# The prefix convolution of the values: from whole-tile passes on GpSimd to fused taps on VectorE

### What does this kernel compute?

```python
CONV_W = 4
xc = jnp.concatenate([conv_prefix.astype(qkv.dtype), qkv], axis=1)
...
conv = sum(xcf[:, tap:tap + l] * cw[tap] for tap in range(CONV_W))
conv = jax.nn.silu(conv)
q, k, v = jnp.split(conv, 3, axis=-1)
...
o, s_new = _gated_delta_chunked(q, k, v, g, beta, s0.astype(F32))
```

### What was edited?

The values' convolution leaves GpSimd, where each tap was a product into `cv_tap` and a sum over both 128-channel blocks. VectorE does it instead as it does that of the keys: one fused operation (`scalar_tensor_tensor`) per tap and block, eight in a step. The list gets one entry per tap, a slot apart, except in step 0, where all four stand in one slot.

```diff
@@ prefix_order
                 if g == "vB":
-                    later.setdefault(max(slot + 1, CONV_V_FROM), []).append(("conv_v", m, 0))
+                    for n in range(CONV):
+                        later.setdefault(max(slot + 1, CONV_V_FROM) + (0 if m == 0 else n), []).append(("conv_v", m, n))
@@ prefix_states, semaphores
-("conv_v", 7)
+("conv_v", 8)
@@ VectorE
+            def conv_values(s, tap):
+                if tap == 0:
+                    need(dve, "kv_in", s, kv_turn("vB", s))
+                    free(dve, "kvc_ready", s)
+
+                    free(dve, "halo_ready", s)
+                    staged_read(dve, "cv", s)
+                else:
+                    need(dve, "conv_v", s, 2 * tap)
+                for n in range(2, 4):
+                    src, out = kv[:, n, tap:tap + TOKENS], cv[:, n, :]
+                    wk = convw[:, 2 + n, tap:tap + 1]
+                    done(ts(out, src, wk, None, M) if tap == 0 else stt(out, src, wk, out, M, A), "conv_v")
@@ GpSimd
-            def conv(s):
-                need(pool, "kv_in", s, kv_turn("vB", s))
-                free(pool, "kvc_ready", s)
-                free(pool, "halo_ready", s)
-                staged_read(pool, "cv", s)
-                out = cv[:, 2:4, :]
-                for tap in range(CONV):
-
-                    pool.wait_ge(S["conv_v"][0], S["conv_v"][1] * s + max(0, 2 * tap - 1)) if s or tap else None
-                    done(tt(cv_tap[:, :, :] if tap else out, kv[:, 2:4, tap:tap + TOKENS],
-                            over(convw[:, 4:6, tap], TOKENS), M), "conv_v")
-                    if tap:
-                        need(pool, "conv_v", s, 2 * tap)
-                        done(tt(out, out, cv_tap[:, :, :], A), "conv_v")
```

More of the change, by code:

```diff
@@ L1499, in prefix_states @@
             ("kv_ps", 2), ("f_ps", 2), ("i_ps", 1), ("att_ps", 2), ("keys_in", 1), ("values_in", 2), ("ls_high", 1), ("ls_low", 1), ("suffix_ps", 1), ("total_ps", 1), ("kv_in", 2), ("f_in", 2),
-            ("a_in", 1), ("vC_ready", 2), ("halo_ready", 1), ("conv_k", 8), ("conv_v", 7),
+            ("a_in", 1), ("vC_ready", 2), ("halo_ready", 1), ("conv_k", 8), ("conv_v", 8),
             ("tanh_ready", 2), ("kvc_ready", 2), ("lab_steps", 3), ("ls_ready", 1), ("gates_ready", 2),
@@ L2421, in _ @@
                     join(s) if k else None
-                elif name in ("split", "conv", "couple", "square", "close", "C"):
-                    {"split": split, "conv": conv, "couple": turned_couplings, "square": squared, "close": closed,
+                elif name in ("split", "conv", "conv_v", "couple", "square", "close", "C"):
+                    {"split": split, "conv": conv, "conv_v": conv_values, "couple": turned_couplings, "square": squared, "close": closed,
                      "C": chain_state}[name](s, k)
@@ L2480, in _ @@
             for name, s, k in ORDER:
-                if name == "conv_v":
-                    conv(s)
-                elif name == "sums":
+                if name == "sums":
                     column_factors(s)
```

### What does the profiler show before the change?

The page is one execution under the profiler, slowest core; times in us unless marked ns, Lnnn a source line. Parts: engine busy times, 40 slices in busy tenths (PEclk is TensorE's granted clock), DMA queues, the critical chain, the costliest instruction groups (busy, mean ns, idle before and its releaser), DMA issues. The chain is left out here.

```text
span 1237.2 us, 44557 instructions; the slowest of 8 cores (1224.3 to 1237.2 us)
## 1 busy us (share of the span) xinstructions
PE 1088.2 (88%) x19954; PEld 976.1 (79%) x19954; DVE 639.3 (52%) x1473; ACT 467.6 (38%) x994; POOL 251.0 (20%) x260
## 2 busy tenths in 40 slices
PE   2698998999999999999999999699977574798877
PEld 2688898889999999999999999678866564567644
DVE  3755676566464464564644510435138535747445
ACT  3535435543444344334443220422153321616422
POOL 0242244133131241221312100010105311200210
PEclk8899999999999999999999999899976556699879
DMA  7422212211302112112022116461000001835441
GB/s 179 139 70 88 54 38 87 88 37 37 87 4 87 53 38 87 29 62 54 36 87 54 42 44 180 117 202 51 5 23 4 6 15 55 298 128 160 159 112 70
DMA packets 77224, 97.84 MB, mean 79 GB/s; under 512 B 13211, under 2 KB 65113, under 8 KB 76898
## 3 DMA queue, kind: packets, MB, share of 16 engines
q1 hardware_dynamic: 73226, 89.61, 24.4%
q0 software_dynamic: 2464, 4.99, 1.1%
q10 hardware_dynamic: 1344, 0.38, 0.1%
HBM read 80.05 MB, written 15.48 MB: 77 GB/s over the span
## 5 line engine op out<-in xcount | busy, mean ns | idle before, releaser
L1746 PE MATMUL p_pj<-p_x_high,p_w_high 128*128 128x256 f32 x672 | 199.7, 297 | 22.3 <-DVE p_w_low L2192 22.1
L1746 PE MATMUL p_pj<-p_w_high,p_x_high 128*128 128x256 f32 (+1 forms) x672 | 197.2, 293 | 2.9 <-DVE p_w_low L2192 2.8
L1746 PE MATMUL p_pj<-p_w_low,p_x_high 128*128 128x256 f32 (+1 forms) x672 | 190.4, 283 | 0.0
L1746 PE MATMUL p_pj<-p_w_high,p_x_low 128*128 128x256 f32 (+1 forms) x672 | 190.3, 283 | 0.0
L1746 PE MATMUL p_pj<-p_x_high,p_w_low 128*128 128x256 f32 x672 | 190.3, 283 | 0.0
L1746 PE MATMUL p_pj<-p_x_low,p_w_high 128*128 128x256 f32 x672 | 190.1, 283 | 0.0
L1746 PEld LDWEIGHTS p_pj<-p_x_high,p_w_high 128*128 128x128 f32 x672 | 128.3, 191 | 26.0 <-issue 22.2
L1746 PEld LDWEIGHTS p_pj<-p_w_high,p_x_high 128*128 128x128 f32 x672 | 127.5, 190 | 6.4 <-DVE p_w_low L2192 2.2
L1746 PEld LDWEIGHTS p_pj<-p_x_low,p_w_high 128*128 128x128 f32 x672 | 128.3, 191 | 0.6 <-issue 0.3
L1746 PEld LDWEIGHTS p_pj<-p_x_high,p_w_low 128*128 128x128 f32 x672 | 128.2, 191 | 0.0
L1746 PEld LDWEIGHTS p_pj<-p_w_low,p_x_high 128*128 128x128 f32 x672 | 127.7, 190 | 0.1
(11 more groups left out here) (676 smaller groups left out, 2360.6 us busy)
## 6 DMA issues: line engine op xcount, KB each, us to landing
p_x_raw<-in_x_fm SPq DMA_DIRECT2D x32, 512.0 KB, 5.8
p_x_rows<-in_x_rows SPq DMA_DIRECT2D x16, 1024.0 KB
work<-in_w_in SPq DMA_DIRECT2D x6, 1024.0 KB, 11.5
work<-in_w_in SPq DMA_DIRECT2D x12, 512.0 KB, 8.3
att_rows<-p_rows SPq DMA_DIRECT2D x20, 256.0 KB, 4.1
wo<-in_w_out SPq DMA_DIRECT2D x6, 512.0 KB, 5.8
c_kT<-att_rows SPq DMA_DIRECT2D x10, 256.0 KB, 4.8
p_rows<-in_w_in SPq DMA_DIRECT2D x8, 256.0 KB, 5.8
```

Source lines behind the costliest of these rows:

```text
L1746: last = mm(out, lhs[a], rhs[b], start=start and n == 0, stop=stop and n == 2)
```

### How fast was the old version?

| | |
|---|---|
| time, median of 3 runs | 1244.25 us (1242.3 to 1246.43) |
| the profiled execution | 1239.01 us, span 1237.2 us (slowest core; the others 1224.3 to 1235.0) |
| TensorE busy | 1088.2 us (88%) |
| VectorE busy | 639.3 us (52%) |
| ScalarE busy | 467.6 us (38%) |
| GpSimd busy | 251.0 us (20%) |
| GpSimd, taps `p_cv_tap<-p_kv,p_convw` (L2449) | 42 in 49.7 us, 1183 ns each |
| GpSimd, sums `work<-work,p_cv_tap` (L2453) | 42 in 56.5 us, 1345 ns each |
| GpSimd's convolution of the values in step 0 | from 35.44 to 44.36 us |

### Did it help?

The kernel needs nearly the same time, 0.39% less.

| | before | after |
|---|---|---|
| time, median | 1246.15 us (20 runs) | 1240.06 us (20 runs) |
| ratio, after to before | | 0.9961, 95% interval 0.9944 to 0.9978 |
| profiled execution | 1239.01 us, span 1237.2 us (core 2) | 1243.37 us, span 1241.6 us (core 4) |
| VectorE busy | 639.3 us | 660.0 us |
| GpSimd busy | 251.0 us | 129.6 us |

The kernel became faster by 0.22 to 0.56%, about 4.9 us by the ratio. The medians are taken over all 20 runs, the ratio over the fast ones alone, without those in which cores of one half of the chip ran at a lower clock; so it isn't the quotient of the medians. The two profiled executions stand the other way round, because each is one execution of its slowest core: the cores of one execution lie 13 us (before) and 21 us (after) apart. Their spans say nothing; where the same row stands in both traces says much.

The account below looks back on a forecast made before the run. TensorE was taken to decide nearly everything, movable only where it waits for VectorE: step 0 and, a little, the narrow steps. 1244.25 - 2.7 + 0.9 - 0.7 = 1241.75 us; forecast 1241.7, within 1237.5 and 1246.5 us 8 times in 10.

Parts of the forecast that it names:

- Without it they take about 3.4 us, 3.3 us are spent on the taps.: Step 0, VectorE: without GpSimd's convolution 6.1 us come free, 3.3 go to value taps; row at 54.02 us about 2.8 sooner.
- TensorE's four waits for the low parts, 2.8 us in all, were to go.: Step 0, TensorE: four waits of 0.65 to 0.74 us go; the 6.94 us wait ends about as much sooner as its chain.
- The narrow steps, 0.9 us charged and 0.7 given back.: Up to 300 us: taps cost 0.3 us in three steps; VectorE operations no longer stretched by GpSimd return 0.7 us.
- The wide steps, in which TensorE is busy throughout, were not to move.: From 300 to 500 us: neither 49.62 us less on GpSimd nor more on VectorE can move the end.
- The strongest way to the other side,: Taps ahead of transposes cost 0.8 us in five or six narrow steps, 4.5 us; step 0's gain eaten on ScalarE: 1248 us.

Follow-up runs that it names:

- the memsets: The changed kernel with sixteen GpSimd memsets of 128x512 in step 0, in place of the spare products; the eight low parts took 3.31 us, no kernel time given.

### Why was the prediction right, and where its steps missed?

**The main cause.** In step 0 GpSimd's convolution ran beside the eight operations with which VectorE makes the low parts of the weights. Both engines read two tensors in SBUF for it, and VectorE's eight took 9.54 us instead of 3.31. With the convolution gone from GpSimd, 6.2 us are won, 3.3 are spent on the taps, and the row on which the rest of step 0 hangs comes 2.95 us sooner (16.57 instead of 19.52 us after the first values are taken). The prediction had 2.8 us for this. It was shown in both directions: with the values of step 0 alone moved to VectorE that distance is 16.57 us, with those of all the other steps moved and step 0 not it is 19.52, and spare products on GpSimd in the changed kernel stretch the same eight operations to 8.83 us. In the time of the kernel the proof is weaker. The mean over the cores fell by 2.7 us (1.6 to either side) and, measured again, by 3.3 us (1.7) with step 0 alone moved, and by 0.2 us (1.5) with all but step 0 moved; the ratio with step 0 alone moved was 0.9995 (0.9973 to 1.0016) and 0.9971 (0.9943 to 0.9999).

**"Without it they take about 3.4 us, 3.3 us are spent on the taps."** Without GpSimd's convolution the eight low parts of the weights were to take 3.4 us, and the new value taps 3.3. Right: 3.31 and 3.32.

**TensorE's four waits for the low parts, 2.8 us in all, were to go.** This step missed. They went, but a wait of 1.21 us for the keys came, since the taps stand ahead of them in VectorE's order, and the wait for the suffix sum grew from 6.94 to 8.35 us: 9.7 us of waiting before, 9.6 after. Nor do the four waits lie behind the row of VectorE on which the rest of step 0 hangs (`p_dtb`, at 54.02 us), as the prediction has it: they end between 40.8 and 44.7 us. The step did no harm to the sum, as the suffix sum is released by VectorE and ScalarE and not by TensorE's arrival; it starts 2.79 us sooner.

**The narrow steps, 0.9 us charged and 0.7 given back.** For the steps up to 300 us the prediction charged the taps that land where VectorE is closely packed, and gave something back for the operations that GpSimd no longer stretches. The traces can't tell the balance of 0.2 us from nothing. Steps 2 to 5 lie 42.3 to 42.8 us apart in both kernels, each within 0.15 us of the one before the change. Step 1 takes 0.37 and, measured again, 0.48 us more after the change; where its values stay on GpSimd it takes 0.22 and 0.10 more, so 0.15 to 0.4 us of it may belong to the taps. From step 1 to 5 the changed kernel loses 0.6 us to the kernel before, and so does the kernel with step 0 alone moved, in which VectorE has no value taps in these steps. VectorE had room: between 60 and 860 us its low parts of x went from 784 to 688 ns each (43.9 to 38.5 us), the diagonals from 13.4 to 7.1 us and the late weights from 8.3 to 5.9 us, 14.1 us of relief in these three against 43 us of taps (3.3 us in each of 13 steps), and from 60 to 300 us no wait of TensorE is put down to any of them.

**The wide steps, in which TensorE is busy throughout, were not to move.** Right: steps 7 to 13 lie 50.0 us apart before and 50.0 to 50.1 after, TensorE busy for 199.98 of 200 us before and 200.00 after. The prediction reads 49.62 us as the work that GpSimd loses there; that is all it did, and it loses 33.8 of it.

**The strongest way to the other side,** a loss of 0.8 us in each narrow step through taps ahead of the transposes, didn't come: TensorE waits for those transposes 4.9 us in five waits before and after, from 60 to 300 us. (Its time of 1248 us should be 1248.75 by its own terms, 1244.25 and 4.5.)

**The sum.** 2.5 us were forecast. The first comparison gave 4.9 us (2.7 to 7.0), a repetition 3.1 us by its ratio of 0.9975 (0.9945 to 1.0005), and the traces 3.0 us. The forecast time of 1241.7 us stands against a measured median of 1240.06 us, and part of that closeness is luck: the forecast starts from 1244.25 us, the median of three runs, where twenty runs of the kernel before gave 1246.15. The gain of 4.9 us is 0.39%, so by the first measurement the change was faster by over 0.3%, to which the prediction gave 0.32, and not within 0.3%, to which it gave 0.56; the repetition, 0.25%, falls on the other side. The mechanism and its size in step 0 were right; if the true gain is over 3 us, no term of the forecast holds the rest, and no trace shows it.

**Which operations were stretched.** Timeline of the kernel before, VectorE, core 2, in step 4, while GpSimd convolved (204.35 to 214.02 us):

```profile
207.27 1.34 DVE L2197 SCALAR_TENSOR_TENSOR p_w_low<-p_rows,normw,p_w_high 128x512 fp32r<-128x512 f32 x1 [0.17 <-ACT p_w_high L1988]
208.53 1.53 DVE L2211 TENSOR_TENSOR p_x_low<-p_x_raw,p_x_high 128x512 fp32r<-128x512 f32 x1
209.98 0.28 DVE L2411 TENSOR_TENSOR p_SB<-p_maps,work 128x128 f32<-128x128 f32 x1
210.18 0.43 DVE L2363 STREAM_TRANSPOSE work<-p_b 128x256 f32<-128x256 f32 x1
210.55 0.38 DVE L2385 TENSOR_TENSOR p_PY<-p_PY,p_b 128x256 f32<-128x256 f32 x1
```

The first two read two tensors in SBUF and take about twice their 0.73 and 0.69 us; the other three have one input in PSUM (`p_maps`, `p_b`), or only one input, and take what they take with GpSimd idle. Over all eight cores `p_PY<-p_PY,p_b` (L2385) takes 0.38 us beside GpSimd's sums and 0.38 us alone. The scaling of the diagonal has only one tensor as its input, in SBUF, and is stretched all the same (timeline of the kernel before, VectorE, core 2, the first row clear of GpSimd, the second beside it):

```profile
30.61 0.48 DVE L2205 TENSOR_SCALAR p_to_col<-p_ident,rstd 128x128 f32<-128x128 f32 x2 [1.78 <-ACT rstd L2003]
...
308.98 1.26 DVE L2205 TENSOR_SCALAR p_to_col<-p_ident,rstd 128x128 f32<-128x128 f32 x2
```

The Trainium skill has this in "SBUF — State Buffer", section "Who interferes with whom": a VectorE instruction with two SBUF inputs contends with a GpSimd instruction that reads SBUF, not with one that only writes it, and `tensor_scalar` can enter a mode that uses both ports and then contends as well. By that rule the spare products had to bring the loss back and the memsets not, except to the `TENSOR_SCALAR`; the runs agree, with 8.83 against 3.31 us for the eight low parts beside the products, 3.31 us beside the memsets, and 1.12 against 0.61 us for the two `TENSOR_SCALAR`.

### What carries over to other kernels?

Look for what else reads SBUF on GpSimd while an operation of VectorE stands on the path: here GpSimd, whose own work ended long before ScalarE's tanh took it up (44.36 us against 57.61), cost 6.2 us on another engine's row, and its idle time and waits showed none of it. Compare the same kind of row beside and clear of GpSimd (9.54 against 3.24 us) rather than the busy shares. Moving such work paid here only where the stretched rows stood on the path, which was so in one step of fourteen; with that one step left on GpSimd no gain was measured (ratio 1.0003, 0.9986 to 1.0021), though VectorE had some 14 us of relief elsewhere in the prefix.

### What did the runs show of the hardware?

- GpSimd and VectorE share unevenly. While GpSimd convolved, VectorE finished about one of its operations per operation of GpSimd's: of the eight low parts the first, which began before GpSimd's first operation, took 0.48 us, and the other seven 1.27 to 1.52 us each beside seven of 1.06 to 1.36 us. GpSimd's own lost less, and not always the same (the profile's spans on GpSimd are rough): its products took 1.11 us there, 1.04 to 1.05 us where VectorE read PSUM beside them, and 1.37 us in step 4, where one began in the middle of VectorE's `p_w_low`.
- GpSimd's memsets, sixteen in 9.35 us, cost VectorE's operations with two SBUF inputs nothing (3.31 us for eight), and nearly doubled the time of its `TENSOR_SCALAR` with one (0.61 to 1.12 us for two).
- TensorE's granted clock fell after a series of short waits. Windows of TensorE (busy, PEclk, DMA, GB/s), kernel before, core 2: it had waited four times for 0.65 to 0.74 us between 40 and 45 us.

```profile
42.00:46.00 4.00, 2.53 (x12) 0.89 0.26 96
46.00:50.00 4.00, 4.00 (x25) 0.68 0.00 0
```

After the change, core 4, in the same stretch:

```profile
46.00:50.00 4.00, 4.00 (x36) 1.00 0.01 2
```

A mean of 0.68 is a part of the stretch at 1.2 and a part at 2.4 GHz. It cost the matmuls (25 instead of 36 in 4 us). By the order of the rows it did not cost the kernel time, as TensorE still had 6.94 us to wait for VectorE and ScalarE; no run changed the clock alone.
